# Hybrid decoder step on one core: another order of VectorE, ScalarE and TensorE between attention and the output projection

## The chip, the cores and the metric

The kernel runs on one core of a Trainium2 chip. Its engines are TensorE (PE in the profile, its weight loads PEld), VectorE (DVE), ScalarE (ACT), GpSimd (POOL) and SyncE (SP, which here only starts transfers). Each engine works through its own queue in the order in which the program gives it; they wait for each other through semaphores (`wait_ge`, `then_inc`). The metric is the device time of one execution in microseconds.

## The reference

One step of a one-layer decoder over 1024 prompt tokens and 64 sample tokens (8 sequences of 8), model width 1024:

```python
z = rmsnorm(h, g_mix) @ w_in                       # q, k, v, og, lr, cv
log_a = log_sigmoid(lr @ w_forget_up + b_forget) / 16
o, s_new = gla_chunked(q * DK**-0.5, k, v, log_a, s0)   # S_t = diag(a_t) S_{t-1} + k_t v_t^T; o_t = q_t S_t
o = rmsnorm(o, g_gla_out) * silu(og)               # 4 heads of 128
u = a * sigmoid(gate)                              # a, gate = the halves of cv, 512 channels
c = silu(layernorm(depthwise_conv31(u)))
h = h + concat(o, c) @ w_out
xn = rmsnorm(h, g_ffn)
h = h + hier_moe(xn)                               # best of 4 groups, then the best 2 of its 8 experts
h = h + sigmoid(rmsnorm(h, g_ple) @ w_ple_gate) * (p @ w_ple_proj)
y = rmsnorm(h, g_final)
```

The outputs are y, the attention states and the last 30 rows of the convolution's input.

## The kernel before

The 1088 tokens are padded to nine tiles of 128 rows (`NT` = 9; tile 8 holds the 64 samples). Nearly all of SBUF is one array `arena` that the stages carve up by hand, so most tiles are called `arena` in the profile. A product in near fp32 precision is made of three fp16 passes: each operand is split into a high half (ACT or POOL rounds it) and a low half (DVE or POOL subtracts), and TensorE adds high·high, high·low and low·high (`PASSES`). All orders are written out by hand; there is no planner.

**Attention.** Its step 0 serves the samples, steps 1 to 8 the prompt tiles 0 to 7. Step i makes q and k on TensorE (`z_chunks` for the last one), multiplies them with the decays on DVE (`decay_qk(i)`, semaphore `qk_rdy`), transposes them on TensorE (`turn(i)`), copies q to SBUF on DVE (`qT_out`) and k on ACT (`kT_out`), makes the scores (`scores(i)`), masks them on DVE (`mask_scores(i)`, semaphore `PT_rdy`), makes the outputs and the state's update on TensorE (`outputs(i-1)`), copies the outputs on ACT (`o_out(i)`), updates the state on DVE (`state(i-1)`), and gates (ACT's `gate_tanh(i)`, DVE's `gate(i)`, semaphore `gog_rdy`). Meanwhile ACT and DVE split the eight row blocks of `w_out` into halves (`split_wo(k)`; DVE's part counts `wl_lo`).

**Output projection.** For token tile n, ACT squares the attention's output (`o_square(n)`), DVE normalises it (`o_norm(n)`, `og_rdy`), TensorE transposes it (`turn_o(n)`), ACT takes the high half (`oT_out(n)`) and DVE the low half (`oT_low(n)`, `catT_l`). That is the first half of the input of the projection. The other half comes from the convolution: DVE subtracts the mean and multiplies with the reciprocal deviation in three blocks of channels (`scale_channels(b)`, tokens 0 to 255, 256 to 639, 640 to 1087, semaphore `ln_x`), ACT applies silu block by block (`cT_rdy`), and POOL makes the two halves of each tile (`conv_tile(n)`: a cast at L794, a subtraction at L797, semaphore `catT_c`). TensorE starts with the rows of `w_out` that belong to the attention's half, for tiles 0 and 1 (`project_part(j, half, range(H))`, 12 matmuls each), and then adds the rest in `project(n, j, half)` (12 matmuls for tiles 0 and 1, 24 for later ones; all at L2161).

**The tile loop** is `tiles(eng, mix)`: tiles 0 and 1 as straight code, 2 to 7 in a loop of two, 8 at the end. In `mix(n)` DVE adds the residual to the result of tile n (`residual`, L1603, `h_rdy`), ACT squares it and takes the root (`h_square`), DVE normalises it in the next tile's turn (`norm_h(n - 1)`, L1583 and L1585, `xn2_rdy`), TensorE transposes that (`turn_xn2`, L2220), ACT and DVE copy the two halves to SBUF (`xn2T_out`), and TensorE makes the 36 router logits (`route`, L2233). SP stores the normalised tile and loads the x tiles of the residual (`mix_io`), the first two of them behind the store of the final state, which waits for `state(7)`.

After the loop come the routing on DVE, 37 expert tiles, and the last stage.

Of the kernel before, what the change touches and what calls it, by code (L numbers as in the profile page):

```python
# [16 lines left out]
KC = D // P  # L17
# [3 lines left out]
NT = SEQ // P + 1  # L21
# [137 lines left out]
def bass_decoder_step(nc, a, o):  # L159

    with ExitStack() as ctx:
# [220 lines left out]
        PT_rdy = sem("PT_rdy")  # L382
# [105 lines left out]
        BLOCKS = [(0, 2 * P), (2 * P, 5 * P), (5 * P, REAL)]  # L488
# [400 lines left out]
        def _(act):  # L889
# [121 lines left out]
            def o_out(i):  # L1011
                act.wait_ge(o_ps, i + 1)
                if i == 5:
                    act.wait_ge(gs_out, 32)
                act.activation(oraw[:, i - 1, :].rearrange("s (p m d) -> s m p d", m=2, d=DV),
                               psum[:, 6:8, 0:HP * DV].rearrange("s m (p d) -> s m p d", d=DV), ACT.Copy).then_inc(o_rdy, 1)
# [46 lines left out]
            def oT_out(n, j):  # L1063
                act.wait_ge(oT_ps, n + 1)
                act.activation(catT[j][0][:, 0:H, :], psum[:, 4, :].rearrange("p (a b) -> p a b", b=P), ACT.Copy,
                               scale=gghalf[:, 0:1]).then_inc(catT_o, 1)
# [47 lines left out]
            kT_out(8)  # L1114
            act.wait_ge(gog_rdy, NT)
            o_square(1, 1)
            o_out(8)
            oT_out(1, 1)
            warm(ACT.Silu, 1)
            for b, (first, end) in enumerate(BLOCKS):  # L1120
                act.wait_ge(ln_x, 2 * b + 2)
                for c in range(CC):
                    act.activation(cT[:, c, first:end], cT[:, c, first:end], ACT.Silu, scale=cvec[:, 1, c:c + 1],
                                   bias=cvec[:, 2, c:c + 1]).then_inc(cT_rdy, 1)

            def xn2T_out(n, j):
                act.wait_ge(xn2T_ps, n + 1)
# [196 lines left out]
        def _(dve):  # L1324
# [90 lines left out]
            def decay_qk(i):  # L1415
                rows_of = slice(0, P if i else NS)
                dve.wait_ge(E_rdy, i + 1)
                dve.wait_ge(qk_ps, i + 1)
                dve.scalar_tensor_tensor(qk[rows_of, 0:QW], bk["qk"][rows_of, 0:QW], DK ** -0.5, E1[rows_of], ALU.mult, ALU.mult)
                dve.tensor_tensor(qk[rows_of, QW:2 * QW], bk["qk"][rows_of, QW:2 * QW], E2[rows_of], ALU.mult).then_inc(qk_rdy, 1)  # L1420
# [19 lines left out]
            def gate(i):  # L1440

                dve.wait_ge(th_rdy, i + 1)
                if i == 5:
                    dve.wait_ge(gs_out, 32)
                dve.scalar_tensor_tensor(gog[:, i - 1, :], th[:], 1.0, bk["og"], ALU.add, ALU.mult).then_inc(gog_rdy, 1)
# [9 lines left out]
            def qT_out(i):  # L1455
                dve.wait_ge(qkT_ps, i + 1)
                dve.tensor_copy(qkT[:, 0:HP, :], bk["qT"][:, 0:HP * P].rearrange("p (a b) -> p a b", b=P)).then_inc(qT_rdy, 1)
# [10 lines left out]
            def mask_scores(i):  # L1468
                t, m = (P, C["cmask"]) if i else (NS, C["cmasks"])
                dve.wait_ge(sc_ps, i + 1)  # L1470
                dve.tensor_tensor(PT[:].rearrange("s (p m) t -> s m p t", m=2)[0:t, :, :, 0:t], SC[0:t, :, :, 0:t],
                                  m[0:t, 0:t].unsqueeze(1).unsqueeze(1).to_broadcast([t, 2, HP, t]), ALU.mult).then_inc(PT_rdy, 1)
# [16 lines left out]
            def split_wo(k):  # L1489
                dve.wait_ge(wl_hi, k + 1)  # L1490
                dve.tensor_tensor(wout[1][:, k, :], wo_raw[k], wout[0][:, k, :], ALU.subtract).then_inc(wl_lo, 1)
# [44 lines left out]
            def o_norm(n, j):  # L1536
                dve.wait_ge(ostd_rdy, n + 1)
                dve.reciprocal(orst[:, j, :], ostd[:, j, :]).then_inc(orst_rdy, 1)
                dve.wait_ge(orst_rdy, n + 1)
                if late(n, 2):  # L1540
                    dve.wait_ge(oT_ps, n - 1)
                for hd in range(H):
                    cols = slice(hd * DV, (hd + 1) * DV)
                    x = dve.scalar_tensor_tensor(og[j][:, cols], oraw[:, bass.ds(n, 1), cols].rearrange("p a b -> p (a b)"),
                                                 orst[:, j, hd:hd + 1],
                                                 gog[:, bass.ds(n, 1), cols].rearrange("p a b -> p (a b)"), ALU.mult, ALU.mult)
                x.then_inc(og_rdy, 1)
# [6 lines left out]
            def scale_channels(b):  # L1554

                first, end = BLOCKS[b]
                over = [v[:, first:end].unsqueeze(1).to_broadcast([P, CC, end - first]) for v in (mean, rstdb)]
                dve.tensor_tensor(cT[:, :, first:end], cT[:, :, first:end], over[0], ALU.subtract).then_inc(ln_x, 1)
                dve.wait_ge(ln_x, 2 * b + 1)
                dve.tensor_tensor(cT[:, :, first:end], cT[:, :, first:end], over[1], ALU.mult).then_inc(ln_x, 1)  # L1560
# [3 lines left out]
            o_norm(0, 0)  # L1564
            split_wo(3)
            oT_low(0, 0)
            for k in range(4, KC):
                split_wo(k)
            decay_qk(8)
            gate(8)  # L1570
            qT_out(8)
            dve.wait_ge(ln_io, 64)
            scale_channels(0)
            mask_scores(8)
            o_norm(1, 1)
            state(7)
            oT_low(1, 1)
            scale_channels(1)
# [319 lines left out]
        def _(pe):  # L1898
# [138 lines left out]
            def outputs(n):  # L2037
                pe.wait_ge(PT_rdy, n + 2)
                pe.wait_ge(Sm_rdy, 2 * n + 1)
                pe.wait_ge(v_rdy, n + 2)  # L2040
                pe.wait_ge(o_rdy, n + 1)
                v = v_sb[(n + 1) % 2]
                for pair in (HEADS[0:2], HEADS[2:4]):
                    for hd, p, rows_of, cols in pair:
                        pe.matmul(psum[:, 6 + hd % 2, DV * p:DV * (p + 1)], qkT[rows_of, p, :], Smid[rows_of, p, :],
                                  start=True, stop=False)
                    for hd, p, rows_of, cols in pair:
                        x = pe.matmul(psum[:, 6 + hd % 2, DV * p:DV * (p + 1)], PT[:, hd, :], v[:, hd * DV:(hd + 1) * DV],  # L2048
                                      start=False, stop=True)
                x.then_inc(o_ps, 1)  # L2050
                for hd, p, rows_of, cols in HEADS:
                    x = pe.matmul(bk["qT"][rows_of, HP * P + DV * p:HP * P + DV * (p + 1)], qk[:, QW + hd * DK:QW + (hd + 1) * DK],
                                  v[:, hd * DV:(hd + 1) * DV], start=True, stop=True)
                x.then_inc(U_ps, 1)
# [94 lines left out]
            def turn_o(n, j):  # L2149
                pe.wait_ge(og_rdy, n + 1)  # L2150
                if late(n, 1):
                    pe.wait_ge(catT_l, n)
                for hd in range(H):
                    x = pe.transpose(psum[:, 4, hd * P:(hd + 1) * P], og[j][:, hd * DV:(hd + 1) * DV], ident)
                x.then_inc(oT_ps, 1)


            def project_part(j, half, chunks):
                for k in chunks:
                    for w, m in PASSES:  # L2160
                        x = pe.matmul(psum[:, 2 * j + half, :], catT[j][w][:, k, :],  # L2161
                                      wout[m][:, k, half * 512:(half + 1) * 512], start=k + w + m == 0,
                                      stop=k == KC - 1 and w == 1)
                return x
# [19 lines left out]
            def project(n, j, half):  # L2184
                pe.wait_ge(catT_l, n + 1)
                pe.wait_ge(catT_c, 2 * n + 2)
                if late(n, 2):
                    pe.wait_ge(h_rdy, n - 1)

                early = isinstance(n, int) and n < 2  # L2190
                project_part(j, half, range(H if early else 0, KC)).then_inc(w_ps, 1)
# [8 lines left out]
            scores(8)  # L2200
            pe.wait_ge(v_rdy, NT)
            project_part(0, 1, range(H))
            outputs(7)
            turn_o(1, 1)
            pe.wait_ge(catT_l, 2)
            pe.wait_ge(gog_rdy, NT)
            pe.wait_ge(E_rdy, NT)
# [27 lines left out]

            def mix(n, j):
                last = isinstance(n, int) and n == NT - 1
                if last:
                    project_samples()
                else:  # L2240
                    project(n, j, 0)
                if late(n, 1):
                    turn_xn2(n - 1, 1 - j)
                if not last:
                    if not (isinstance(n, int) and n == 0):
                        turn_o(n + 1, 1 - j)
                    project(n, j, 1)
                if late(n, 1):
                    route(n - 1, 1 - j)
# [216 lines left out]
```

## Time and profile before

| | |
|---|---|
| three runs, us | 993.25, 993.58, 995.18 (median 993.58) |
| profiled execution, us | 994.21 |
| its span, us | 992.3 |
| mean granted TensorE clock | 0.974 of 2.4 GHz |
| busy: TensorE, its weight loads | 920.0 (93%), 496.3 (50%) |
| busy: DVE, ACT, POOL | 705.8 (71%), 491.3 (50%), 203.2 (20%) |

Times within the profile are microseconds from the start of the span. The profile comes from one further execution with the hardware profiler. The stretch that the change touches lies between 324 and 368.

### The profile page before, as it was taken

How to read it: one execution, taken by the hardware profiler on the slowest of the kernel's cores; microseconds unless marked ns; L12 is line 12 of the kernel's file. 1: busy time of each engine (PE TensorE's matmuls, PEld its weight loads, DVE VectorE, ACT ScalarE, POOL GpSimd, SP SyncE). 2: the span in 40 equal slices, each digit the busy share in tenths (PEclk: the TensorE clock that was granted, in tenths of full speed). 3: DMA queues.
4: the chain of work that ended last, by engine and by line, in shares of the span. 5: the costliest groups of instructions: out<-in, count | busy, mean ns of one | idle time of the engine just before them, and what ended most of it. 6: DMA issues, size and time to landing. Idle time of an engine off the chain costs nothing.

```text
span 992.3 us, 13899 instructions
## 1 busy us (share of the span) xinstructions
PE 920.0 (93%) x4855; PEld 496.3 (50%) x4855; DVE 705.8 (71%) x846; ACT 491.3 (50%) x774; POOL 203.2 (20%) x199
## 2 busy tenths in 40 slices
PE   3999889999999789997699999999999999979995
PEld 2666545555555345555245555454545554434442
DVE  6679988799864753446876777767676756477774
ACT  5543044343446543223446565656556554446775
POOL 3000093990001031110112222222222222200000
PEclk9999989999999999999799999999999999979998
DMA  8245091001004222227699999999999988653421
GB/s 301 91 154 156 24 87 29 16 1 43 1 1 146 85 96 71 85 74 282 266 360 376 407 362 351 353 373 366 384 370 368 359 302 333 231 194 145 159 94 64
DMA packets 59924, 197.42 MB, mean 199 GB/s; under 512 B 21020, under 2 KB 26856, under 8 KB 45160
## 3 DMA queue, kind: packets, MB, share of 16 engines
q1 hardware_dynamic: 47864, 175.24, 50.1%
q0 software_dynamic: 11296, 18.98, 5.2%
q10 hardware_dynamic: 720, 2.62, 0.6%
q8 instruction: 27, 0.44, 0.2%
q14 instruction: 17, 0.14, 0.0%
HBM read 185.09 MB, written 33.72 MB: 221 GB/s over the span
## 4 chain that ended last, share of the span: by engine, by line
PE 80%; DVE 10%; DMA 3%; ACT 3%; issue 3%; POOL 0%; SPq 0%; POOLq 0%; DVEq 0%; ACTq 0%
PE psum L2301 18%; PE psum L2319 12%; PE psum L1956 9%; PE psum L1916 9%; PE psum L2378 9%; PE psum L2161 8%; PE psum L2288 4%; DVE arena L1373 4%; PE psum L2233 1%; PE psum L1987 1%; DMA arena<-in_x 1%; PE psum L2048 1%; DMA arena<-xn,idx 1%; PE psum L2220 1%; DMA xn<-arena 1%
## 5 line engine op out<-in xcount | busy, mean ns | idle before, releaser
L2301 PE MATMUL psum<-arena 128*128 128x512 f16 x888 | 199.1, 381 | 4.4 <-issue 2.5
L1731 DVE TENSOR_TENSOR arena<-arena 128x1024 f16<-128x1024 f32 x148 | 174.4, 1219 | 6.7 <-ACT arena L1176 6.7
L1373 DVE SCALAR_TENSOR_TENSOR arena<-arena,wc 128x1024 f32<-128x1024 f32 x120 | 164.7, 1372 | 3.3
L1176 ACT ACTIVATE arena<-arena 128x1024 f16<-128x1024 f32 x148 | 147.7, 1049 | 10.5 <-DMA arena<-in_w_gu 8.7
L2301 PEld LDWEIGHTS psum<-arena 128*128 128x128 f16 x888 | 87.0, 98 | 102.4 <-issue 4.4
L2319 PE MATMUL psum<-arena 128*128 128x512 f32 x296 | 133.2, 593 | 1.2 <-DVE arena L1769 1.2
L1956 PE MATMUL psum<-arena 128*128 128x512 f16 x504 | 115.8, 388 | 0.0
L1916 PE MATMUL psum<-arena 128*128 128x384 f16 (+1 forms) x576 | 91.3, 321 | 0.8 <-DVE arena L1339 0.8
L2161 PE MATMUL psum<-arena 128*128 128x512 f16 x384 | 86.9, 383 | 3.1 <-DVE arena L1551 1.6
L2378 PE MATMUL psum<-arena 128*128 128x512 f16 x384 | 86.9, 387 | 2.5 <-DVE arena L1843 2.5
L2319 PEld LDWEIGHTS psum<-arena 128*128 128x128 f32 x296 | 53.4, 190 | 54.6 <-issue 54.5
L1956 PEld LDWEIGHTS psum<-arena 128*128 128x128 f16 x504 | 49.0, 100 | 60.6 <-issue 7.8
L1916 PEld LDWEIGHTS psum<-arena 128*128 128x128 f16 x576 | 56.8, 99 | 33.7 <-issue 2.9
L1735 DVE TENSOR_TENSOR arena<-psum,arena 128x1024 f16<-128x1024 f32 x37 | 45.3, 1224 | 35.3 <-ACT arena L1180 35.2
L1184 ACT ACTIVATE arena<-psum 128x256 f32<-128x256 f32 x37 | 14.2, 385 | 112.4 <-PE psum L2301 112.4
L829 POOL DMA_INDIRECT yrows<-arena,idy x31 | 36.4, 1175 | 152.1 <-DVE arena L1769 147.2
L825 POOL DMA_INDIRECT arena<-xn,ids x34 | 35.8, 1053 | 148.2 <-PE psum L2288 100.6
L2378 PEld LDWEIGHTS psum<-arena 128*128 128x128 f16 x384 | 38.1, 100 | 48.1 <-issue 6.3
L2161 PEld LDWEIGHTS psum<-arena 128*128 128x128 f16 x384 | 37.8, 100 | 46.3 <-issue 3.6
L1759 DVE TENSOR_TENSOR arena<-arena,psum 128x256 f32<-128x256 f32 x37 | 15.6, 422 | 56.5 <-ACT arena L1184 56.5
L2288 PE MATMUL psum<-cst,arena 128*128 128x128 f32 x368 | 48.7, 276 | 6.5 <-DVE arena L1839 4.2
L2288 PEld LDWEIGHTS psum<-cst,arena 128*128 128x128 f32 x368 | 43.6, 143 | 16.9 <-DVE arena L1839 5.0
(310 smaller groups left out, 1171.8 us busy)
## 6 DMA issues: line engine op xcount, KB each, us to landing
arena<-in_w_gu SPq DMA_DIRECT2D x74, 1024.0 KB, 9.6
arena<-in_w_dn SPq DMA_DIRECT2D x37, 1024.0 KB, 7.6
arena<-yrows SPq DMA_DIRECT2D x23, 512.0 KB, 5.3
side<-in_w_tok SPq DMA_DIRECT2D x16, 388.0 KB, 3.6
arena<-in_x SPq DMA_DIRECT2D x9, 512.0 KB, 4.4
xn<-arena SPq DMA_DIRECT2D x9, 512.0 KB, 2.9
out_y<-arena SPq DMA_DIRECT2D x9, 512.0 KB, 3.0
arena<-in_w_cv SPq DMA_DIRECT2D x4, 1024.0 KB, 7.1
```

The costliest lines, as they stand in the source:

```text
L829: pl.indirect_dma_start(a["yrows"], bass.IndirectOffsetOnAxis(rows_of, 0), yt[s], None, bounds_check=2 * TOK - 1, oob_is_err=False).then_i ...
L1176: act.activation(wsp[s][0][:, part], wgu[s][:, part], ACT.Copy).then_inc(ws_hi, 1)
L1373: dve.scalar_tensor_tensor(acc, src, w[:, k:k + 1], acc, ALU.mult, ALU.add).then_inc(conv, 1)
L1731: dve.tensor_tensor(wsp[s][1][:, part], wgu[s][:, part], wsp[s][0][:, part], ALU.subtract).then_inc(ws_lo, 1)
L1735: dve.tensor_tensor(xgT[s][1], psum[:, 0:2, :].rearrange("p a (b c) -> p (a b) c", c=P), xgT[s][0], ALU.subtract).then_inc(xgT_v, 1)
L1916: x = pe.matmul(psum[:, 2 * b + part, 0:WIDE[b]], wcv[c % 2][w][:, k, col:col + P], xnT[m][:, k, b * BLK:b * BLK + WIDE[b]], start=k + w + ...
L1956: x = pe.matmul(out, xnT[w][:, k, bass.ds(n * P, P)], wtok[m][:, k, col:col + width], start=k + w + m == 0, stop=k == KC - 1 and w == 1)
L2161: x = pe.matmul(psum[:, 2 * j + half, :], catT[j][w][:, k, :], wout[m][:, k, half * 512:(half + 1) * 512], start=k + w + m == 0, stop=k == ...
L2288: x = pe.transpose(psum[:, k // 4, (k % 4) * P:(k % 4 + 1) * P], src[:, k * P:(k + 1) * P], ident)
L2301: x = pe.matmul(psum[:, 2 + s, :], xgT[s][w][:, k, :], wsp[s][m][:, k, :], start=k + w + m == 0, stop=k == KC - 1 and w == 1)
L2319: x = pe.matmul(psum[:, 6 + half, :], hT[:, k, :], wdn[s][:, k, half * 512:(half + 1) * 512], start=k == 0, stop=k == FC - 1)
L2378: x = pe.matmul(psum[:, 2 + 4 * j + half, :], x3T[j][w][:, k, :], wgate[k][m][:, 0, half * 512:(half + 1) * 512], start=k + w + m == 0, st ...
```

## The change

Four places change; no instruction that computes is added or removed.

- ACT: the silu of block 0 moves ahead of `oT_out(1, 1)` and `o_out(8)`, and these two change places. The silus of blocks 1 and 2 stay behind them.
- DVE: `decay_qk(8)` moves ahead of `split_wo(6)` and `split_wo(7)`; `qT_out(8)` comes ahead of `gate(8)`; `split_wo(6)` stands between the decay and `qT_out(8)`, `split_wo(7)` behind the gate; `o_norm(1, 1)` moves ahead of `mask_scores(8)`.
- TensorE: `turn_o(1, 1)` moves ahead of `outputs(7)`, with a wait for `PT_rdy` of the last step ahead of it (the transposes of `turn_o` write a bank of PSUM, 4, in which scores of this step lie until they are masked).
- TensorE in the tile loop, tile 1 only: both halves of `project(1, ..)` come first, then `turn_xn2(0)`, `turn_o(2)` and `route(0)`. Before, `turn_xn2(0)` and `turn_o(2)` stood between the halves.

```diff
--- before.py
+++ after.py
@@ -1114,14 +1114,20 @@
             kT_out(8)
             act.wait_ge(gog_rdy, NT)
             o_square(1, 1)
-            o_out(8)
-            oT_out(1, 1)
             warm(ACT.Silu, 1)
-            for b, (first, end) in enumerate(BLOCKS):
+
+            def silu_channels(b):
+                first, end = BLOCKS[b]
                 act.wait_ge(ln_x, 2 * b + 2)
                 for c in range(CC):
                     act.activation(cT[:, c, first:end], cT[:, c, first:end], ACT.Silu, scale=cvec[:, 1, c:c + 1],
                                    bias=cvec[:, 2, c:c + 1]).then_inc(cT_rdy, 1)
+
+            silu_channels(0)
+            oT_out(1, 1)
+            o_out(8)
+            silu_channels(1)
+            silu_channels(2)
 
             def xn2T_out(n, j):
                 act.wait_ge(xn2T_ps, n + 1)
@@ -1564,15 +1570,17 @@
             o_norm(0, 0)
             split_wo(3)
             oT_low(0, 0)
-            for k in range(4, KC):
-                split_wo(k)
+            split_wo(4)
+            split_wo(5)
             decay_qk(8)
+            split_wo(6)
+            qT_out(8)
             gate(8)
-            qT_out(8)
+            split_wo(7)
             dve.wait_ge(ln_io, 64)
             scale_channels(0)
+            o_norm(1, 1)
             mask_scores(8)
-            o_norm(1, 1)
             state(7)
             oT_low(1, 1)
             scale_channels(1)
@@ -2200,8 +2208,9 @@
             scores(8)
             pe.wait_ge(v_rdy, NT)
             project_part(0, 1, range(H))
+            pe.wait_ge(PT_rdy, NT)
+            turn_o(1, 1)
             outputs(7)
-            turn_o(1, 1)
             pe.wait_ge(catT_l, 2)
             pe.wait_ge(gog_rdy, NT)
             pe.wait_ge(E_rdy, NT)
@@ -2235,6 +2244,13 @@
 
             def mix(n, j):
                 last = isinstance(n, int) and n == NT - 1
+                if isinstance(n, int) and n == 1:
+                    project(n, j, 0)
+                    project(n, j, 1)
+                    turn_xn2(n - 1, 1 - j)
+                    turn_o(n + 1, 1 - j)
+                    route(n - 1, 1 - j)
+                    return
                 if last:
                     project_samples()
                 else:
```

## Rows read from the trace of the kernel before

**Rows 1.** The page: share of the chain of waits by engine.

```profile
PE 80%; DVE 10%; DMA 3%; ACT 3%; issue 3%; POOL 0%; SPq 0%; POOLq 0%; DVEq 0%; ACTq 0%
```

**Rows 2.** TensorE's timeline from 315: start, length, engine, line; idle before and releaser.

```profile
319.95 4.05 PE L1987 MATMUL psum<-arena 128*128 128x512 f16 x18
329.01 0.76 PE L2020 MATMUL psum<-cst,qk 128*128 128x128 f32 x2 [5.01 <-issue]
...
342.23 5.35 PE L2161 MATMUL psum<-arena 128*128 128x512 f16 x24 [1.57 <-DVE arena L1551]
349.14 7.93 PE L2161 MATMUL psum<-arena 128*128 128x512 f16 x36 [1.56 <-POOL arena L797]
360.20 1.97 PE L2220 MATMUL psum<-cst,arena 128*128 128x128 f32 x8 [3.13 <-DVE arena L1585]
```

**Rows 3.** The chain of waits in order of time: start, length, what.

```profile
330.42 3.61 PE psum L2161 x12
...
334.67 2.70 PE psum L2161 x12
337.36 0.42 PE psum L2045 x4
...
340.08 0.60 PE psum L2154 x4
...
365.70 1.71 PE psum L2233 x16
367.41 5.18 PE psum L2161 x24
372.59 0.87 PE psum L2220 x8
```

**Rows 4.** Stretches: length, busy, instructions; PEclk 1.00 is 2.4 GHz, 0.50 is 1.2.

```profile
330.00:332.00 2.00, 2.00 (x7) 0.50 0.04 8
...
454.80:456.80 2.00, 1.98 (x18) 2.00 (x19) 1.21 (x2) 0.75 (x1) 0.00 (x0) 1.00 0.76 241
```

**Rows 5.** DVE's timeline, the same columns.

```profile
323.62 2.35 DVE L1491 TENSOR_TENSOR arena<-side,arena 128x1024 f16<-128x1024 f32 x2
...
328.16 0.42 DVE L1419 SCALAR_TENSOR_TENSOR qk<-psum,E 128x256 f32<-128x256 f32 x1
...
332.04 1.22 DVE L1560 TENSOR_TENSOR arena<-arena 128x1024 f32<-128x1024 f32 x1
334.71 0.69 DVE L1471 TENSOR_TENSOR PT<-psum,cst 128x512 f32<-128x512 f32 x1 [1.45 <-PE psum L2033]
...
340.13 0.61 DVE L1478 SCALAR_TENSOR_TENSOR St<-psum,EL,Slast 128x128 f32<-128x128 f32 x2 [3.46 <-PE psum L2052]
341.43 0.75 DVE L1551 SCALAR_TENSOR_TENSOR arena<-psum,gghalf,arena 128x512 f16<-128x512 f32 x1 [0.69 <-ACT arena L1065]
...
354.62 1.23 DVE L1603 TENSOR_TENSOR arena<-psum,side 128x1024 f32<-128x1024 f32 x1 [2.56 <-PE psum L2161]
...
358.87 1.28 DVE L1585 SCALAR_TENSOR_TENSOR arena<-arena,rst,g 128x1024 f32<-128x1024 f32 x1
...
360.38 1.14 DVE L1544 SCALAR_TENSOR_TENSOR og<-arena,orst 128x128 f32<-128x128 f32 x4
...
368.91 1.28 DVE L1585 SCALAR_TENSOR_TENSOR arena<-arena,rst,g 128x1024 f32<-128x1024 f32 x1 [0.17 <-DVE rst L1583]
```

**Rows 6.** ACT: the stretch of `o_square(1, 1)`, and three rows of its timeline.

```profile
330.73:333.61 2.88, 2.85 (x11) 0.72 0.03 6
...
341.41 1.28 ACT L916 ACT_TABLE_LOAD   x1
...
342.81 2.06 ACT L1123 ACTIVATE arena<-arena,cvec 128x256 f32<-128x256 f32 x4
...
350.91 2.72 ACT L1123 ACTIVATE arena<-arena,cvec 128x448 f32<-128x448 f32 x4 [2.74 <-DVE arena L1560]
```

**Rows 7.** Transfers of x into `side`, from 340 to 362.

```profile
DMA to landing us min/median/max: 3.9/4.0/4.7
```

## The prediction

> **What bounds the kernel now.** I read the chain of waits of the whole page first: TensorE holds 80% of it, DVE 10% [rows 1]. A change of orders can then only pay where TensorE stands still, so next comes TensorE's timeline through the edited stretch. The reader should look at the bracketed idle times [rows 2]: the last z group ends at 324.00, then 5.01 us idle before `turn(8)`, 1.57 before `project_part(1, ..)`, 1.56 before `project(0, ..)`, 3.13 before `turn_xn2(0)`: 11.27 us of the 43 between 324.0 and 367.4. From 367.41 on TensorE has no gap in the tile loop [rows 3]. The granted clock costs more: behind the first gap it stands at 1.2 GHz (0.50, rows 4), and behind the last one eight transposes take 1.97 that take 0.87 in the next tile [rows 2, 3]. Behind the two short gaps 24 matmuls take 5.35, as good as in the loop (5.18). The timelines of DVE and ACT say who was late in each gap [rows 5, 6].
>
> The labels need care. "issue" ahead of 329.01 is in fact DVE: `turn(8)` waits for `decay_qk(8)`, which ran at 328.16 behind four `split_wo` that started at 323.62 [rows 5], while its inputs were there by 324.0, when the last z group ended.
>
> **The change, step by step.** I rebuild the schedule with the durations of the trace and compare the moment at which `project(2, ..)` begins, 367.41 before [rows 3]. Before 324 nothing changes.
>
> *Step 1, `decay_qk(8)` ahead of two splits.* The four splits and the decay's start are 4.54 apart [rows 5], so 1.14 each; two remain ahead: the decay starts at 325.9, and ends 0.75 later (two ops of 0.42 that overlap) at 326.7. `turn(8)` starts at 326.8 instead of 329.01, and the gap is 2.8 instead of 5.0. Clock: the low rate cost `turn(8)` 1.41 (329.01 to 330.42) where five small fp32 groups at full rate need about 0.8 (four take 0.60 at 340.08, rows 3), and the next twelve matmuls 3.61 against 2.70 [rows 3]: 1.5 in all. A gap of 2.8 lies between 1.57 (no fall) and 3.13 (a fall) [rows 2], so the bounds are 0 and 1.5 lost; I take 0, because the two gaps that did cost the clock were both longer. TensorE: turn to 327.6, twelve matmuls to 330.3, scores(8) 0.65 (334.03 to 334.67) to 331.0, twelve more to 333.7.
>
> *Step 2, who is late next: DVE.* After the decay it does `split_wo(6)` to 327.9, `qT_out(8)` 0.34, `gate(8)` 0.65 (same size as the mask's 0.69), `split_wo(7)` 1.14, `scale_channels(0)` 2.45 (two of 1.22), `o_norm(1,1)` 1.35 (0.17 + 1.14), `mask_scores(8)` 0.65 [rows 5]: together 6.6, so PT is there at 334.5. `o_norm` needs ACT's `o_square(1,1)`, 2.88 long [rows 6], which waits for the gate (328.9): ready at 331.8, before DVE asks at 332.5. Moving `gate` behind `qT_out` is thus free; without cover it would cost one for one from 0.7 us on. The added wait for PT_rdy stands ahead of `turn_o(1,1)`, and behind it in TensorE's queue only `turn_o` and `outputs(7)`; the latter needed PT anyway, so it holds TensorE 0.8 (333.7 to 334.5), of which og is ready for most. Had the clock fallen, TensorE would arrive at 335.2: 0.7 later, no more.
>
> *Step 3, outputs and the second tile.* `turn_o(1,1)` 0.60, then `outputs(7)` 2.72 (337.36 to 340.08) [rows 3]: end at 337.8. `state(7)` 0.61, `oT_low(1,1)` 0.75 [rows 5]: catT_l at 339.15, where it was 342.18. Putting `turn_o` first hides the ACT half of this, as `oT_out(1,1)` can run from 335.2. But ACT now has the Silu table (1.28, and 0.2 for the call that loads it) and `silu_channels(0)` 2.06 [rows 6] ahead of it: 331.8 + 3.5 = 335.3, then 0.7 for `oT_out`: 336.0, still 2.4 before `state(7)` is done. So the new order in ACT's queue costs nothing; without that cover, again one for one. TensorE idles 1.4 here (337.8 to 339.2), about as before, and starts `project_part(1, ..)` at 339.2 instead of 342.23: **3.1 won**.
>
> *Step 4, the silu first.* Before, the silu of block 0 ended at 344.87 [rows 6], and TensorE waited for POOL's `conv_tile(0)` until 349.14 [rows 2]: 4.3 for a cast and a subtraction, beside DVE's scaling of the next blocks. Now the silu ends at 335.3, and POOL even at that old length by 339.6; needed at 344.5. The gap of 1.56 is gone: **4.7 won**. POOL's work moves to where DVE waits for TensorE.
>
> *Step 5, two halves ahead of the transposes.* 24 + 24 matmuls at about 5.2 to 5.4 each from 339.2: `project(0, ..)` is complete at 349.7. The residual 1.24, and from its start at 354.62 to the end of the norm at 360.15 were 5.53 [rows 5] (ACT's square, a table load and the root lie between): xn2 is there at 355.3. The other inputs of this chain are not later: the x tile lands 3.9 to 4.7 after its issue [rows 7], which follows `state(7)` (338.4) by two stores; even 4 us for these would leave 347.1, and it is needed at 349.7; the last silu ended at 353.6 [rows 6] and everything ahead of it in DVE's queue is 3.1 earlier, so 350.5, against 351.0 when ACT must start squaring. TensorE meanwhile does `project(1, ..)` entirely, 5.2, to 354.9, and idles 0.4 to 0.5 where it idled 3.1. So the clock should hold: transposes 0.87 instead of 1.97 [rows 2, 3], end 356.2.
>
> *Step 6, what is now bare.* `turn_o(2)` needs `o_norm(2)`, 1.36 after the norm's end (360.38 + 1.14 against 360.15) [rows 5]: 356.7, 0.4 idle; 0.60 to 357.3. `route(0)` needs DVE's copy, behind `o_norm`: 357.3; it takes 1.71 [rows 3], to 359.1. Before, half of `project(1, ..)` filled this place; now nothing stands between, and `oT_low(2)` (357.3 + 0.7 + 0.75 = 358.8) is ready in time. `project(2, ..)` starts at 359.1 or 359.2.
>
> **Sum:** 367.41 - 359.15 = 8.3 us. Cross-check by TensorE: idle 11.27 before against 2.8 + 0.8 + 1.4 + 0.5 + 0.5 = 6.0 now, 5.3 less; low clock 1.5 less behind the first gap and 1.6 behind the last (7.21 from 360.20 to 367.41 against 0.87 + 0.44 + 2.6 + 1.71 at full rate): 8.4. Behind this point every load, store and wait is tied to these engines' progress, so the gain is carried to the end. The profiled execution took 994.21 (span 992.3, 1.9 around it), which gives 985.9; its time is 0.6 above the median of 993.58, which gives 985.3. I take **985.6**.
>
> **Rivals.**
> *A, the clock falls in the first gap* (2.8 is nearly 3.13): 0.7 less as step 2 shows, 986.3.
> *B, it falls around the transposes.* Between 354.9 and 359.2 TensorE now does only transposes and 36-column matmuls, with two short gaps. If that lets the clock fall, the same 1.6 as before is paid: 987.2. Against it: from 454.8 to 456.8, after the loop, TensorE also does only such work, behind more of it, and the clock stayed at 1.00 [rows 4]. The Trainium skill, TensorE: Matmul & The Clock Gate, Part 4: PE-mode transpose, says that full clock does not engage for transposes, which do not count as busy in the same way; by that rule this rival would hold, and the sum would be 6.7. The trace does not agree with it in that stretch.
> *C, part of it is given back later.* The first experts start after a long DVE stretch, and their clock depends on where TensorE's pauses fall; twice the 1.5 of a fall: 988.6.
> *D, no change:* the tile loop or the experts are bound by transfers that do not move. Against it: no gap on TensorE from 367.41 on, and TensorE's 80% of the chain [rows 1, 3]. 993.9.
> *E, slower:* the tile loop no longer hides DVE. xn2 of tile 1 was ready at 370.19 [rows 5] for a transpose at 372.59 [rows 3], 2.4 slack; after the change `residual(1)` comes at 358.8, the norm ends at 363.2, TensorE asks at 364.3: 1.1 left, and about 0.5 for `turn_o(3)`. If this slack did not recover and each of the seven tiles from 2 on waited over 1.5 us at `turn_o`, more than 10.3 would be lost: 996. From `residual(2)` on, however, it is TensorE's own matmul that comes last, so the slack should return to 2.4.
>
> **Chances.** My forecast (985.0 to 986.6) 0.60; A 0.15; B 0.08; C 0.10; D 0.04; E 0.03. To leave out no more than 2 in 10 the range reaches from 984.2 (the full 8.3 from the lowest run, 993.25, and 0.7 of step 1's clock to spare) to 988.2 (B, and most of C). A change under 0.2% (2 us) can't be told from none: faster 0.93, same 0.04, slower 0.03.
>
> **What the new profile would show.** `turn(8)` at 326.8 and its five matmuls in 0.8; PT_rdy at about 334.5 with under 1 us idle ahead of `turn_o(1,1)`; `project_part(1, ..)` at 339.2; no gap ahead of `project(0, ..)`; `turn_xn2(0)` at about 355.3 with 0.5 idle; `project(2, ..)` at 359.2, with a clock of 1.00 from 330 on. Wrong it would be if DVE waited for ACT ahead of `o_norm(1,1)`, if ACT's silu held back `oT_out(1,1)` past 338, or if TensorE showed new gaps behind 360.

## The result, and the profile after

14 executions of the changed kernel have a median of 989.48 us (986.05 to 991.62), against 994.33 (989.42 to 996.63) of 14 executions of the kernel before. The ratio is 0.9954, 95% interval 0.994 to 0.9968: 4.6 us faster, at least 3.2 and at most 6.0. The sign was right, but 989.48 lies outside the stated range of 984.2 to 988.2; I had promised 8.3. Some 0.75 of the miss in the absolute time is the starting point: I counted from 993.58, the median of three executions, and the 14 have 994.33.

TensorE's timeline of the changed kernel, for comparison with [rows 2, 3] (start, length, engine, line, instructions, idle before and releaser):

```profile
319.01 4.05 PE L1995 MATMUL psum<-arena 128*128 128x512 f16 x18
325.79 0.46 PE L2028 MATMUL psum<-cst,qk 128*128 128x128 f32 x2 [2.73 <-issue]
...
326.41 2.75 PE L2169 MATMUL psum<-arena 128*128 128x512 f16 x12
...
329.74 2.76 PE L2169 MATMUL psum<-arena 128*128 128x512 f16 x12
333.19 0.66 PE L2162 MATMUL psum<-cst,v 128*128 128x128 f32 x4 [0.69 <-DVE PT L1477]
...
337.94 15.71 PE L2169 MATMUL psum<-arena 128*128 128x512 f16 x72 [1.38 <-DVE arena L1557]
354.20 1.10 PE L2229 MATMUL psum<-cst,arena 128*128 128x128 f32 x8 [0.54 <-DVE arena L1593]
356.67 0.66 PE L2162 MATMUL psum<-cst,og 128*128 128x128 f32 x4 [1.37 <-DVE og L1550]
357.36 2.01 PE L2242 MATMUL psum<-wr,arena 128*128 128x36 f32 x16
359.18 6.99 PE L2169 MATMUL psum<-arena 128*128 128x512 f16 x24
366.01 1.04 PE L2229 MATMUL psum<-cst,arena 128*128 128x128 f32 x8
```

This execution is 0.94 ahead of the first profile already at the start of the last z group (319.01 against 319.95), before anything was changed. So I count from the start of that group ("the mark" below) and measure what I call **the stage**: from there to the start of `turn_xn2(1)`, 52.47 before (319.95 to 372.42, which is 0.17 ahead of the chain's 372.59 in rows 3) and 47.00 after. Two later profiles of the kernel before give 52.99 and 52.96, so 5.5 to 6.0 were won in the stage. The first gap is 2.73 instead of 5.01, the transposes and matmuls behind it are at full rate (12 in 2.75), `turn_o(1, 1)` waits 0.69, `project_part(1, ..)` starts 18.93 after the mark instead of 22.28, and its 24 matmuls and the 48 of `project` run in one row of 72: the gap ahead of `project(0, ..)` is gone. Counted from the start of the group, all up to `turn_xn2(0)` lies within 0.4 of the forecast. Then two things are new: 1.37 idle ahead of `turn_o(2)`, where 0.4 was forecast, and 24 matmuls of `project(2, ..)` that take 6.99 instead of 5.35.

DVE and POOL at that place, in their timelines of the changed kernel:

```profile
354.37 2.25 DVE L1550 SCALAR_TENSOR_TENSOR og<-arena,orst 128x128 f32<-128x128 f32 x4
356.54 0.68 DVE L1598 COPY arena<-psum 128x512 f32<-128x512 f32 x1
```

```profile
353.80 0.81 POOL L794 CAST arena<-arena 128x512 f16<-128x512 f32 x1 [3.23 <-PE psum L2169]
354.79 1.24 POOL L797 TENSOR_TENSOR arena<-arena 128x512 f16<-128x512 f32 x1 [0.18 <-POOL arena L794]
355.99 0.47 POOL L808 TENSOR_TENSOR Smid<-wr,gcol 128x144 f32<-128x144 f32 x1
```

The four operations of `o_norm(2)` take 2.25, against 1.14 in [rows 5]. By line 1550's durations in ns (shortest, median, longest), the shortest took 0.34, and one took 1.24, as long as POOL's subtraction of `conv_tile(3)`. That subtraction ran from 354.79 to 356.03, and the long operation, the third of the four, from 354.94 to 356.18:

```profile
L1550 DVE SCALAR_TENSOR_TENSOR og<-arena,orst x4: 339/450/1239, 354.4 to 356.1; 128x128 f32<-128x128 f32 x4
```

In the kernel before, POOL's part of tile 3 ran at 365.84, because it waits for `project(1, ..)` as a whole, and DVE's `o_norm(2)` (360.38 to 361.52) had long been done:

```profile
365.84 0.61 POOL L794 CAST arena<-arena 128x512 f16<-128x512 f32 x1 [9.26 <-PE psum L2161]
366.63 1.16 POOL L797 TENSOR_TENSOR arena<-arena 128x512 f16<-128x512 f32 x1 [0.18 <-POOL arena L794]
```

The clock in the changed kernel, in stretches of half a us (PEclk is the last but two; 1.00 is 2.4 GHz, 0.50 is 1.2):

```profile
358.50:359.00 0.50, 0.50 (x7) 1.00 0.00 0
359.00:359.50 0.50, 0.50 (x4) 0.60 0.00 0
...
362.00:362.50 0.50, 0.50 (x2) 0.50 0.00 0
362.50:363.00 0.50, 0.50 (x4) 0.98 0.00 0
```

TensorE had done only transposes and 36-column matmuls since 353.65, with 1.9 idle among them; the clock fell at 359.1 and was back at 362.5.

### The profile page after: what moved, and what is told of

Same layout as the page of the kernel before. It is cut to its first block, busy times and chain, and to the rows that moved or that the text cites. A ratio compares the mean times of both kernels' runs of the same rounds, so it can differ in the third digit from the quotient of the medians.

```text
span 984.9 us, 13899 instructions
## 1 busy us (share of the span) xinstructions
PE 916.4 (93%) x4855; PEld 493.3 (50%) x4855; DVE 703.1 (71%) x846; ACT 489.8 (50%) x774; POOL 196.9 (20%) x199
## 3 DMA queue, kind: packets, MB, share of 16 engines
q1 hardware_dynamic: 47864, 175.24, 50.6%
## 4 chain that ended last, share of the span: by engine, by line
PE 72%; DVE 17%; DMA 4%; issue 4%; ACT 3%; SPq 0%; POOLq 0%; DVEq 0%; ACTq 0%; POOL 0%
PE psum L2317 19%; PE psum L2335 12%; PE psum L1964 10%; PE psum L2394 9%; PE psum L2169 8%; DVE arena L1379 7%; PE psum L2304 4%; PE psum L2242 1%; DVE arena L1405 1%; PE psum L1924 1%; DMA arena<-in_x 1%; PE psum L2056 1%; DMA arena<-xn,idx 1%; PE psum L1995 1%; PE psum L2324 1%
## 5 line engine op out<-in xcount | busy, mean ns | idle before, releaser
L1743 DVE TENSOR_TENSOR arena<-psum,arena 128x1024 f16<-128x1024 f32 x37 | 45.3, 1223 | 35.2 <-ACT arena L1186 35.2
```

Source lines behind the costliest of these rows:

```text
L1743: dve.tensor_tensor(xgT[s][1], psum[:, 0:2, :].rearrange("p a (b c) -> p (a b) c", c=P), xgT[s][0], ALU.subtract).then_inc(xgT_v, 1)
```

## The experiments

All are small edits; "stage" is the one above. Four expectations (of the front edits alone, of the loop edit alone, and the first ones under POOL's tile 3 and under the filled gaps) count it from the end of the z group to the end of `project(2, ..)`, which gives 3.9 less (4.05 for the group, less 0.17): 48.6 there is 52.5 here. Further profiles of the same kernel are told with it, since one profile is one throw of the clock.

### The front edits alone

In `mix` of TensorE the seven lines for `n == 1` are taken out of the changed kernel.

```diff
             def mix(n, j):
                 last = isinstance(n, int) and n == NT - 1
-                if isinstance(n, int) and n == 1:
-                    project(n, j, 0)
-                    project(n, j, 1)
-                    turn_xn2(n - 1, 1 - j)
...
```

> The changed kernel with the edit of the tile loop taken back: tile 1 has its transposes between the halves of project(1, ..) again. I measure the stage from the end of the last z group to the end of project(2, ..): 48.6 us before, 43.1 in the changed kernel, 40.3 by the prediction. Theory: the front edits carried all that they promised (4.9), and the loop edit was worth only 0.6 instead of 3.6, since it drew a slow o_norm(2) and a fall of the clock. Then the stage is 43.7 here, with a gap of about 3.1 ahead of turn_xn2(0) and slow transposes behind it, and the total is within 1 us of the changed kernel. Rival: steps 5 and 6 were worth their 3.6 and the loss lies elsewhere: stage 46.7, total 3.5 above the changed kernel.

Measured: ratio 0.9964 (0.9944 to 0.9984), stage 48.15 (319.29 to 367.44). The stage is 1.15 longer than the changed kernel's and 4.3 shorter than the first profile of before (4.8 shorter than the two later ones). By this count 47.6 and 50.6 were expected, so it is near the theory and far from the rival: the loop edit brought about a third of what I had put on it. The old gap is back, and the clock falls a little later than before, so that the transposes of `turn_xn2(0)` are still fast and `turn_o(2)` and the matmuls pay (3.96 for 12, against 2.88):

```profile
354.48 1.10 PE L2229 MATMUL psum<-cst,arena 128*128 128x128 f32 x8 [3.13 <-DVE arena L1593]
355.84 1.12 PE L2162 MATMUL psum<-cst,og 128*128 128x128 f32 x4 [0.27 <-DVE og L1550]
356.75 3.96 PE L2169 MATMUL psum<-arena 128*128 128x512 f16 x12
```

### The loop edit alone

The same seven lines, put into the kernel before.

> The kernel before with the edit of the tile loop alone. Theory: POOL's conv_tile(3) starts as soon as project(1, ..) is complete, right beside o_norm(2), whose four operations take 2.2 instead of 1.1, and the clock falls in or behind the transposes and route(0): stage 47.9 to 48.6 (gain 0 to 0.7). Rival: by the prediction's steps 5 and 6 the loop edit alone gives 3.6: stage 45.0.

Measured: ratio 0.9998 (0.9975 to 1.002), stage 50.63, 1.8 shorter than before; between the 51.8 to 52.5 of the theory and the 48.9 of the rival. `o_norm(2)` takes longer as the theory says (its gap is 1.38), but here the clock held:

```profile
360.13 0.66 PE L2154 MATMUL psum<-cst,og 128*128 128x128 f32 x4 [1.38 <-DVE og L1544]
...
362.60 5.35 PE L2161 MATMUL psum<-arena 128*128 128x512 f16 x24
```

So I took a second profile:

> The loop edit alone, once more, for its clock. The changed kernel let the clock fall in all three of its profiles, this one held it in its one, with the same gaps. If that was chance, it can fall here (stage 52.3); if the front edits matter, it holds (50.6).

This time the clock fell, and already ahead of `route(0)`, which pays too (3.56 instead of 1.95); the stage takes 53.3, longer than in the kernel before:

```profile
360.13 0.94 PE L2154 MATMUL psum<-cst,og 128*128 128x128 f32 x4 [1.38 <-DVE og L1544]
360.87 3.56 PE L2233 MATMUL psum<-wr,arena 128*128 128x36 f32 x16
364.23 6.81 PE L2161 MATMUL psum<-arena 128*128 128x512 f16 x24
```

In these two profiles the edit alone gives from 1.8 won to 0.8 lost against the first profile of before, depending on whether and where the clock falls; the timed executions show no gain.

### The changed kernel again

> The changed kernel once more, for its clock. In its first profile the clock stood at 0.50 from 359.1 to 362.5 and project(2, ..) took 6.99; in the kernel with the loop edit alone the same gaps (0.55 and 1.38) and the same slow o_norm(2) left the clock at 1.00. Theory: whether it falls is chance in this stretch; the slow o_norm(2) (2.25) and the gap of 1.37 come every time, the stage from the start of the last z group to turn_xn2(1) is 47.0 with a fall and 45.3 without. Rival: it falls every time the front edits are in.

> The same kernel and the same expectations as in the run before it: o_norm(2) 2.25, gap 1.37 ahead of turn_o(2), stage 47.0 with a fall of the clock or 45.3 without.

Measured: 985.85 and 990.83 us in single runs; stages 47.49 and 46.99. In both the gap was 1.38 or 1.37 and the clock fell at the end of `route(0)` (2.28 and 2.38 instead of 1.95) and stood low in `project(2, ..)` (6.71 and 6.61). In the first, `turn(8)` and the twelve matmuls behind it were slow as well (12 in 3.55 behind the gap of 2.73): rival A of the prediction happened, for 0.5 us. The fall ahead of or in `project(2, ..)` came all three times in this kernel, as the expectation's rival had it; the loop edit alone let the clock fall in one profile of two, so the front edits are not what it needs.

### POOL's tile 3 after `o_norm(2)`

```diff
                 pl.wait_ge(cT_rdy, 4 if n < 2 else 8 if n < 5 else 12)
+                if n == 3:
+                    pl.wait_ge(og_rdy, 3)
                 conv_tile(n, n % 2)
```

> The changed kernel, with POOL's conv_tile(3) also waiting until o_norm(2) is done. Theory: POOL and DVE slowed each other, so o_norm(2) takes 1.14 again, turn_o(2) starts 1.1 earlier (gap 0.3 instead of 1.37), stage 42.0 or less. Rival: o_norm(2) was slow for another reason (the x tile's load and the store run beside it): still 2.2, stage 43.1. On the clock, one theory is that the idle time in this stretch made it fall: with 1.1 less idle it stays at 1.00 and the stage is 40.4. The other is that transposes and 36-column matmuls themselves don't keep it up: it falls all the same, stage 42.0.

> The kernel with POOL's later start once more. Theory: without POOL beside it o_norm(2) takes 1.14 every time; stage 44.2 if the clock holds. If TensorE's idle time is what lets it fall, the gaps of 0.54 and 0.27 are too small and it holds again; if it is the light work, it can fall here too: 45.8.

> POOL's later start once more, timed: the version that the experiments point to. Stage 44.2 with the clock at 1.00; total 6 to 8 below the kernel before, so a ratio of 0.992 to 0.994 against 0.9954 of the changed kernel.

The three profiles have stages of 44.20, 44.21 and 44.25. That is the stage of the prediction, 52.5 less 8.3; that it fits to 0.1 is partly luck, as `project_part(1, ..)` started 0.3 earlier than forecast and the way from there to `project(2, ..)` took 0.1 to 0.3 longer. Against the two later profiles of before it is 8.8 less. TensorE and DVE in the first of them:

```profile
354.89 1.09 PE L2231 MATMUL psum<-cst,arena 128*128 128x128 f32 x8 [0.54 <-DVE arena L1595]
356.25 0.66 PE L2164 MATMUL psum<-cst,og 128*128 128x128 f32 x4 [0.27 <-DVE og L1552]
356.94 1.95 PE L2244 MATMUL psum<-wr,arena 128*128 128x36 f32 x16
358.72 5.35 PE L2171 MATMUL psum<-arena 128*128 128x512 f16 x24
363.90 1.04 PE L2231 MATMUL psum<-cst,arena 128*128 128x128 f32 x8
```

```profile
355.06 1.14 DVE L1552 SCALAR_TENSOR_TENSOR og<-arena,orst 128x128 f32<-128x128 f32 x4
```

`o_norm(2)` is back at 1.14, the gap at 0.27, and `project(2, ..)` at 5.35 with the clock at 1.00, all three times, though the work between 354.9 and 358.7 is the same light kind as before. Timed, the ratio is 0.9929 (0.9904 to 0.9954) in six executions with a median of 987.0, and 0.9895 (0.9868 to 0.9923) in six later ones with a median of 984.9: between them 4.6 to 13 us below the kernel before. Both intervals contain the 0.9917 of the prediction (8.3 of 994); the second ratio is lower than the 0.992 to 0.994 that I expected for it. The stage is the shortest here; in whole executions this version can't be told from the changed kernel with filled gaps below (0.992).

### The gaps filled

The changed kernel with matmuls that nobody reads in its two gaps:

```diff
                     project(n, j, 1)
+                    fill(5, 2)     # matmul(psum[:, 5, :], wout[0][:, 0, 0:P], wout[0][:, 0, 0:512]), twice
                     turn_xn2(n - 1, 1 - j)
+                    fill(7, 6)
                     turn_o(n + 1, 1 - j)
```

> The changed kernel plus 8 fp16 matmuls of 512 columns whose results nobody reads: 2 in the gap ahead of turn_xn2(0), 6 in the gap ahead of turn_o(2). They are extra work, placed where TensorE idled 0.54 and 1.37 us. Theory: wide matmuls in those gaps keep the clock at 1.00 and project(2, ..) takes 5.3 instead of 7.0: stage 41.5. Rival: the light work behind them (four transposes, sixteen 36-column matmuls) still lets the clock fall: stage 43.1 or slightly more.

Measured: ratio 0.992 (0.989 to 0.9951), stage 45.32. `o_norm(2)` still takes 2.25, but `project(2, ..)` takes 5.35. More work and less time: the fall alone is worth 1.7. The same filling, with 2 + 2 matmuls, beside POOL's later start:

> POOL's later start, and 2 + 2 of the unread wide matmuls in the gaps of 0.54 and 0.27. Theory: stage 44.2 to 44.4, clock 1.00, total 7 to 8 below the kernel before, and no better than the later start alone where that one's clock holds. Rival: the total stays at the changed kernel's, since the time comes back behind the loop.

Ratio 0.9933 (0.9912 to 0.9955), stage 44.21: nothing on top, as the clock held there already. Then the filling with light work only, `pe.transpose(psum[:, bank, 0:P], ident, ident)` 4 and 11 times:

> The changed kernel with its two gaps (0.54 and 1.37) filled by 4 and 11 unread fp32 transposes of 128 columns instead of wide matmuls. TensorE is then never idle here, but does nothing but transposes and 36-column matmuls for 4.9 us. If idle time lets the clock fall, it holds: stage 45.3. If it is work of this light kind that does not keep it up, as the rule on transposes says, it falls as in the changed kernel or sooner: 47.0 or more.

> The same once more, as one profile is one throw: clock held and stage 45.3 if idle time is the cause, a fall and 47.0 or more if light work is.

In both the clock stood at 1.00 through the transposes and `route(0)`, and `project(2, ..)` took 5.35. The second has a stage of 45.33. The first has 47.42, but for another reason: its clock fell in the first gap, and all twelve matmuls behind it were slow. TensorE of the first:

```profile
320.82 0.77 PE L2028 MATMUL psum<-cst,qk 128*128 128x128 f32 x2 [2.74 <-issue]
...
322.02 5.19 PE L2169 MATMUL psum<-arena 128*128 128x512 f16 x12
...
350.63 0.60 PE L2250 MATMUL psum<-cst 128*128 128x128 f32 x4
351.33 1.09 PE L2229 MATMUL psum<-cst,arena 128*128 128x128 f32 x8
352.26 1.36 PE L2250 MATMUL psum<-cst 128*128 128x128 f32 x11
353.81 0.66 PE L2162 MATMUL psum<-cst,og 128*128 128x128 f32 x4 [0.18 <-DVE og L1550]
...
356.28 5.35 PE L2169 MATMUL psum<-arena 128*128 128x512 f16 x24
```

### Single moves of the front taken back

DVE with `decay_qk(8)` behind all the splits and `gate(8)` ahead of `qT_out(8)` again:

> The changed kernel with DVE's decay_qk(8) behind all splits and gate(8) ahead of qT_out(8) again; all else stays changed. Theory (step 1): the gap ahead of turn(8) is 5.0 again, the clock falls in it, project_part(1, ..) starts 22.1 after the start of the last z group instead of 18.9, so nearly all of the 3.35 that the front edits won ahead of it hangs on this one move. Rival: turn_o ahead of outputs(7) and the other moves carry half of it: 20.5.

`project_part(1, ..)` starts 21.98 after the mark (342.20; 18.93 in the changed kernel), the gap is 5.01 and the twelve matmuls take 4.02. So 3.05 of the 3.35 hang on these two moves. Step 1 put the win on the decay's, and step 2 called the gate's free; this run doesn't part them:

```profile
329.28 0.60 PE L2026 MATMUL psum<-cst,qk 128*128 128x128 f32 x2 [5.01 <-issue]
...
330.32 4.02 PE L2167 MATMUL psum<-arena 128*128 128x512 f16 x12
...
342.20 15.71 PE L2167 MATMUL psum<-arena 128*128 128x512 f16 x72 [1.37 <-DVE arena L1557]
```

ACT with `oT_out(1, 1)` and `o_out(8)` ahead of the table and all silus again:

> The changed kernel with ACT's old order: oT_out(1, 1), o_out(8), then the table and all silus. Theory (step 4): the silu of block 0 ends about 6 us later, at 340 on the changed kernel's time, POOL's conv_tile(0) runs beside DVE's scaling and takes 4.1, and TensorE waits about 1.0 ahead of project(0, ..); stage 1.0 longer than the changed kernel's. Rival: the silu had slack enough and the gap stays at 0.

The gap ahead of `project(0, ..)` is back at 1.56, more than the 1.0 that I expected, mostly because POOL's cast and subtraction take 1.65 and 2.71, 4.5 with the step between, where I had taken 4.1 for them:

```profile
340.61 1.65 POOL L794 CAST arena<-arena 128x512 f16<-128x512 f32 x1 [20.39 <-ACT arena L1125]
342.45 2.71 POOL L797 TENSOR_TENSOR arena<-arena 128x512 f16<-128x512 f32 x1 [0.18 <-POOL arena L794]
```

The stage is 50.26, 3.3 longer; 1.7 of it is the gap and what it moves, and the rest again the clock, which fell already in `route(0)` (3.60).

### The kernel before again

> The kernel before once more, for a second profile. Expected: the stage from the start of the last z group to turn_xn2(1) takes 52.5 again, with gaps of 5.0, 1.6, 1.6 and 3.1. What comes behind it took 619.9 in the first profile of the kernel before, and 618.9 to 622.2 in the nine kernels since. If nothing is given back behind the stage, this run lies inside that band; if the changed kernels lose behind it, this one is at 620 or less again.

> The kernel before, third profile. What lies behind the stage took 619.9 and 620.8 in its first two, and 618.9 to 622.9 in twelve profiles of edited kernels, with a mean of 621.6. If about 1 us is given back there, this one is below 621 again; if not, it can lie anywhere in the band.

Stages 52.99 and 52.96, with gaps of 5.01, 1.57, 1.56 and 3.13: the expected gaps, and 0.5 more than the expected 52.5. The twelve matmuls behind the first gap take 4.16 and 4.14 there instead of 3.81, and the twelve behind the last 3.05 and 3.04 instead of 2.88. What lies behind the stage took 620.8 and 620.2, with 619.9 in the first profile; in 15 profiles of edited kernels 618.9 to 622.9, mean 621.6. All three lie below 621, as they would if 1 us were given back, but also inside the band of the edited kernels, and three are too few to say that 1 us is given back there (rival C of the prediction): most of the spread is in the 37 expert tiles (355.1 to 359.1 from the first `gate_up` to the last), in no order by kernel. This stays open.

## Why the prediction was wrong

| step | forecast | measured |
|---|---|---|
| 1: mark to `turn(8)` | 6.85, clock kept | 6.78; clock kept in 10 of 12 profiles |
| 2: wait ahead of `turn_o(1, 1)` | 0.8 | 0.69 |
| 3: mark to `project_part(1, ..)` | 19.25 | 18.93 |
| 4: gap ahead of `project(0, ..)` | 0 | 0 |
| 5: gap ahead of `turn_xn2(0)` | 0.4 to 0.5 | 0.54 |
| 6: gap ahead of `turn_o(2)` | 0.4 | 1.37 |
| 6: `project(2, ..)` | 5.2, clock kept | 6.61 to 6.99 |
| stage won | 8.3 | 5.5 (47.0 against 52.5), 6.0 against the later profiles |

**Steps 1 to 5 held**, each within 0.4; taken back, the moves of the decay and of the silu cost about what they were said to win.

**Step 6 failed**, in its first term: `o_norm(2)` was priced at the 1.36 of [rows 5], a duration from a moment at which POOL was idle. It took 2.25 for its four operations instead of 1.14, and TensorE waited 1.37 instead of 0.4. Step 5 had just moved the end of `project(1, ..)` ahead of this moment, and `conv_tile(3)` on POOL waits for exactly that. I followed POOL for tile 0, where I even noted that its work moves to where DVE waits, and not for tile 3. The price is 1.1 in the stage, and the later start of POOL gives it back. This agrees with the Trainium skill, SBUF — State Buffer, Who interferes with whom: a VectorE instruction with two SBUF inputs (those of `o_norm` are `oraw` and `gog`) contends with a GpSimd instruction that reads SBUF, and the port pair that they share is an exclusive lock. In numbers it is the one operation of 1.24 that ends 0.15 after the subtraction of 1.24 beside it.

**The clock is the second term, and follows from the first.** With the gaps of 0.54 and 1.37 it fell in 6 of 7 profiles of four kernels; with 0.54 and 0.27, or with the gaps filled, in 0 of 7. Rival B named this fall and had its price right (1.6; 1.7 of the stage measured). It spoke of light work with two short gaps, forecast at 0.5 and 0.4; with gaps about that size (0.54 and 0.27) the clock held in 3 of 3 profiles. So the 0.08 given to it was not refuted for the stretch as forecast: the stretch that came had a second gap of 1.37.

Neither half of B's condition is enough alone. Light work without the idle time kept the clock: 5.6 us of nothing but transposes and 36-column matmuls (350.63 to 356.28 in the rows above), with the idle time down to 0.2, stood at 1.00 twice. By the Trainium skill, TensorE: Matmul & The Clock Gate, Part 4: PE-mode transpose, the full clock does not engage for transposes, as they don't count as busy in the same way. These two profiles do not agree with it: the clock, up before the transposes, stayed up through 3.7 us of them and the 1.95 of `route(0)`. Nor is the sum of the idle time enough. The changed kernel has a stretch with as much of it 21 us earlier, around `turn_o(1, 1)` and `outputs(7)` (gaps of 0.69 and 1.38). In the ten profiles with these two gaps, the clock stood at 1.00 through them and the matmuls behind were at full rate. Both stretches in the changed kernel (length, TensorE's busy time, granted clock):

```profile
332.50:338.00 5.50, 3.44 (x30) 1.00 0.00 0
353.50:359.00 5.50, 3.55 (x28) 1.00 0.55 191
```

The first had 2.06 idle and no fall behind it; the second 1.95, and the clock fell at 359.1. What the runs show is that taking the idle time out of the second stretch keeps the clock there, by heavy work, by light work or by a faster `o_norm(2)`. Why the same idle time did not lower it in the first stretch, whether through the other kind of work (128-column matmuls of `outputs(7)`) or something else, stays open.

Together 1.1 + 1.7 = 2.8 is what the stage lacks: 44.2 with neither, 45.3 with the first alone, 47.0 with both. At the level of whole executions the 5.5 to 6.0 of the stage stand against 4.6 (3.2 to 6.0).

Smaller: for step 1 I took no fall at a gap of 2.8, a guess between 1.57 and 3.13, and priced a fall at 0.7. It came in 2 of 12 profiles, for 0.5 and 2.1.

## What to carry to other kernels

When an edit lets an engine finish a piece of work earlier, list every engine that waits for that semaphore, POOL too, and look at what now runs beside what; a duration from the old trace holds only beside its old neighbours. Where TensorE does short work with gaps in it, don't judge the clock by the longest gap alone, and take its cost as a second, random term. Here eight matmuls that nobody reads, put into the gaps, showed what that term was worth (1.7). And to see an effect of 1 or 2 us in executions that differ by 5 to 10, measure the stage in the trace between two fixed instructions, in more than one profile.

## What was unexpected in the hardware

A fall of the clock cost about 1.7 where it met mainly the 24 matmuls of `project(2, ..)` (6.61 to 7.03 instead of 5.35) and 3.1 to 3.2 where it met all of `route(0)` and them (sixteen 36-column matmuls in 3.56 or 3.60 instead of 1.95, and then 6.81 or 6.94 instead of 5.35). In the changed kernel it stood at 1.2 GHz for 3.4 us (359.1 to 362.5), in the loop edit's second profile for 6.8 (360.4 to 367.2). After the same gap of 2.73, twelve matmuls took 2.75 in ten profiles, 3.55 in one and 5.19 in another. Eight extra matmuls made the stage 1.7 shorter. And about 2 us of idle time in 5.5 came ahead of a fall in one place and of none in another.
